# A mixer in three rounded products, and two modulation groups at other places

### What does this kernel compute?

```python
def first_block(x, c, ...):                      # 256 tokens of width 1024, fp32
    mod = silu(c) @ w_ada + b_ada                # 6 vectors of 1024: shift, scale, gate, twice
    h = modulate(rmsnorm(x, g_norm1), sh1, sc1)
    x = x + gt1 * hybrid_mixer(h, ...)
    h = modulate(rmsnorm(x, g_norm2), sh2, sc2)
    x = x + gt2 * hierarchical_moe(h, ...)       # 32 experts, top 2
    return rmsnorm(x, g_final)

def hybrid_mixer(h, ...):
    # glu, q, k, v, o, g_a, g_b are column blocks of h @ w_in (1024 wide lhs)
    u = layernorm(causal_dwconv(glu, conv_dw_w))      # 31 taps
    y_a = silu(u) @ w_conv_out
    hm = groupnorm(mlstm(q, k, v, i, f)) * sigmoid(o)
    y_b = hm @ w_m_out
    return (sigmoid(g_a) * y_a + sigmoid(g_b) * y_b) @ w_out

# second part: its 12 modulation vectors come from silu(c_2) @ ada_w_2 + ada_b_2
```

### What was edited?

The weights of w_in from tile 4 on, of conv_out, m_out and w_out are split in halves of the ring slot: ScalarE casts both halves, VectorE subtracts the first, GpSimd the second. The high half lies in ring_low at the next slot number, which therefore counts as a slot of its own in the plan (the items named high), and each product becomes three fp32r products. The left sides (hT, uT, hmT, the merged h) are split into high and low parts too. Modulation group 4 (items 16 to 19) is loaded behind w_out and read in the routing; group 5 (items 20 to 23) is loaded behind the last expert, ahead of a_qkv, and read between the last scatter and the norm. The taps of the convolution are cut at other points, and the sums of the modulation rows (add_rows) stand at other places.

```diff
-    after = [2, 3, 2, 3, 2, 3, 2, 3, 0, 0]
+    after = [2, 2, 2, 2, 1, 1, 1, 1, 0, 0]
...
         plan[f"w_in{j}"] = g
         g += 1
+        if j >= 4:
+            plan[f"high_in{j}"] = g
+            g += 1
...
-    for name, k in (("conv_out", 1), ("m_out", 1), ("w_out", 2), ("moe", 3 * NBLK), ("a_qkv", 6), ("ada6", 4), ("ada7", 4),
+    for name, k in (("conv_out", 1), ("high_conv", 1), ("m_out", 1), ("high_m", 1), ("w_out0", 1), ("high_w0", 1),
+                    ("w_out1", 1), ("high_w1", 1), ("ada4", 4), ("moe", 3 * NBLK), ("ada5", 4), ("a_qkv", 6), ("ada6", 4), ("ada7", 4),
...
+        def parts_of(name, n, kc=KC):
+            g = plan[name]
+            size = SLOT // 2
+            return tuple(v[:, z % NS, n * size:(n + 1) * size].rearrange("p (c n) -> p c n", c=kc // 2)
+                         for v, z in ((ring_low, g + 1), (ring_low, g), (ring, g)))
...
@@ first_late (SyncE, behind the experts)
-                for j in range(NS):
+                for j in range(4):
                     g = LATE + j
                     sp.wait_ge(ring_used, n0 + j - NS + 1)
+                    sp.dma_start(slot(g, 2, 2048), ada_source(20 + j)).then_inc(full_late[g % NS], 16)
+                for j in range(2):
+                    g = LATE + 4 + j
+                    sp.wait_ge(ring_used, n0 + 4 + j - NS + 1)
                     sp.dma_start(slot(g, KC, 512), kxn(a["a_w_qkv_2"][0])[:, :, j * 512:(j + 1) * 512])\
...
@@ GpSimd, between the stores of the modulation rows
+            def low_second(name, kc=KC):
+                s_ = SPLIT.index(name)
+                pool.wait_ge(in_high, 2 * s_ + 2)
+                high_, low_, w = parts_of(name, 1, kc)
+                pool.tensor_tensor(low_, w, high_.bitcast(F32), ALU.subtract).then_inc(in_low2, 1)
...
@@ TensorE
+            def split_products(name, outs, ts, hi, lo, kc=KC, c0=0, ready=None, last_use=True):
...
+                for hf in range(2):
+                    pe.wait_ge((in_low, in_low2)[hf], s_ + 1)
+                    w = parts_of(name, hf, kc)
+                    for y, zs in ((0, (0, 1)), (1, (0,))):
+                        for bank_, t in zip(banks, ts):
+                            for k in range(nk):
...
+                                for z in zs:
+                                    last = pe.matmul(bank_[:, :], (hi, lo)[y][:, nk * hf + k, t * P:(t + 1) * P],
+                                                     w[z][:, k, c0:c0 + 512], start=(hf == k == y == z == 0),
+                                                     stop=(hf == 1 and k == nk - 1 and y == 1))
...
+            partial(16, bank_of("slot", 1))
             norm_feature(1, h)
...
+            partial(17, bank_of("slot", 1))
             o = output("rank", 0)
...
+            partial(18, bank_of("slot", 1))
...
+            partial(19, bank_of("slot", 1))
             gate_up(0)
...
             late[0] = True
+            for n in range(20, 24):
+                partial(n, sc[0])
+            pe.wait_ge(row_done, 6)
             norm_feature(2, ysum)
...
@@ ScalarE, between its takes
+            def cast_in(name, n=None, kc=KC):
+                s_, g = SPLIT.index(name), plan[name]
+                act.wait_ge(ring_used, g + 1 - NS + 1)
+                wait_item(act, g)
+                for n in (range(2) if n is None else (n,)):
+                    high_, _, w = parts_of(name, n, kc)
+                    act.copy(high_, w).then_inc(in_high, 1)
...
@@ VectorE
+            def low_first(name, kc=KC):
+                dve.wait_ge(in_high, 2 * SPLIT.index(name) + 1)
+                high_, low_, w = parts_of(name, 0, kc)
+                dve.tensor_tensor(low_, w, high_.bitcast(F32), ALU.subtract).then_inc(in_low, 1)
...
             glu()
+            add_rows(1)
+            u_taps(0, 7)
             q_conv(0)
-            add_rows(1)
-            u_taps(0, 3)
+            u_taps(7, 12)
...
+            low_first("w_in4")
             q_conv(1)
-            u_taps(3, 9)
+            low_first("w_in5")
             add_rows(2)
-            u_taps(9, 14)
+            u_taps(12, 17)
+            low_first("w_in6")
+            u_taps(17, 22)
+            low_first("w_in7")
+            u_taps(22, 27)
+            low_first("w_in8")
+            u_taps(27, CONV_W)
             add_rows(3)
-            u_taps(14, CONV_W)
-            add_rows(4)
-            add_rows(5)
...
             subtract("a_qkv", 0)
+            wait_stored(dve, 4)
             add_sums(0)
+            add_rows(5)
```

More of the change, by code:

```diff
@@ L55, in stream_plan @@
 def stream_plan():
-    after = [2, 3, 2, 3, 2, 3, 2, 3, 0, 0]
-    assert 4 + sum(after) == 24
+    after = [2, 2, 2, 2, 1, 1, 1, 1, 0, 0]
+    assert 4 + sum(after) == 16
     plan = {"ada0": 0}
@@ L215, in build @@
         hmT = qpad[:, :, 0:S]
-        sga = h
+        ulo = mixr[:, 0:CC * S].rearrange("p (a b) -> p a b", b=S)
+        uhi = mixr[:, CC * UP:CC * (UP + S)].rearrange("p (a b) -> p a b", b=S)
+        mhi = mixr[:, CC * (UP + S):CC * (UP + 2 * S)].rearrange("p (a b) -> p a b", b=S)
+        mlo = mixr[:, CC * (UP + 2 * S):CC * (UP + 2 * S + QP)].rearrange("p (a b) -> p a b", b=QP)[:, :, 0:S]
+        sga = mod[:, 0:3:2, :]
         sgb = mod[:, 3:5, :]
@@ L305, in rows_at @@
         def rows_at(g):
-            return part[:, g % 2, :] if g < 6 else late_rows
+            return part[:, g % 2, :] if g < 5 else late_rows
         tmp = part
@@ L355, in build @@
         f_full, fs_done, f_done, facc_full = (sem(n) for n in ("f_full", "fs_done", "f_done", "facc_full"))
+        in_high, in_low, in_low2, lhs_high, lhs_low = (
+            sem(n) for n in ("in_high", "in_low_first", "in_low_second", "lhs_high", "lhs_low"))
         k_rstd, k_ready = sem("k_rstd"), sem("k_ready")
@@ L375, in wait_chunk @@
             eng.wait_ge({"act": ht_act, "dve": ht_dve}[who], n)
-        turned_rows = {0: 2, 1: 4, 2: 5, 3: 6, 4: 7, 5: 9, 6: 24, 7: 37, 8: 51}
-        ROWS_AFTER = {2: 1, 5: 2, 6: 3, 7: 4}
+        turned_rows = {0: 2, 1: 4, 2: 5, 3: 7, 4: 14, 5: 15, 6: 24, 7: 37, 8: 51}
+        ROWS_AFTER = {3: 1, 5: 2}
         HALF_NORMS = {1: 0, 4: 1, 5: 2, 6: 3, 7: 4}
@@ L387, in half_of @@
             return ring[:, g % NS, 2048 * (n % 2):2048 * (n % 2) + 2048].rearrange("p (c n) -> p c n", n=512)
-        LATE = plan["a_qkv"]
+        HIGH_SLOTS = [g for name, g in plan.items() if name.startswith("high")]
+        SPLIT = [f"w_in{j}" for j in range(4, 10)] + ["conv_out", "m_out", "w_out0", "w_out1"]
+        def parts_of(name, n, kc=KC):
[3 more added lines that the diff above has]
+                         for v, z in ((ring_low, g + 1), (ring_low, g), (ring, g)))
+        LATE = plan["ada5"]
         assert LATE % NS == (plan["moe"] + 3 * MAIN) % NS
@@ L395, in wait_item @@
             v = 16 * (n // NS + 1)
+            if g < LATE:
+                v -= 16 * len([z for z in HIGH_SLOTS if z <= g and z % NS == g % NS])
             if i is not None:
@@ L553, in _ @@
             for j in range(2):
-                g = plan["w_out"] + j
+                g = plan[f"w_out{j}"]
                 load(slot(g, KC, 512), kxn(a["w_out"][0])[:, :, j * 512:(j + 1) * 512], g)
+            for n in range(16, 20):
+                ada(n)
             gate = a["w_e_gate"][0].rearrange("e (p c) n -> e p (c n)", c=KC)
@@ L606, in _ @@
                 first_late(0)
+            for j in range(2, 6):
+                g = plan["a_qkv"] + j
+                load(slot(g, KC, 512), kxn(a["a_w_qkv_2"][0])[:, :, j * 512:(j + 1) * 512], g)
             for n in range(24, 32):
@@ L744, in _ @@
                 root(rstd[:, 0, t:t + 1], stat[:, 0, t:t + 1], stat2[:, 0, t:t + 1], D, RMS_EPS, rstd_done)
-            for g in range(6):
-                store_rows(g)
-                if g + 2 < 6:
+            def low_second(name, kc=KC):
[3 more added lines that the diff above has]
+                pool.tensor_tensor(low_, w, high_.bitcast(F32), ALU.subtract).then_inc(in_low2, 1)
+            for g in range(4):
+                if g == 2:
+                    low_second("w_in5")
+                if g == 3:
+                    low_second("w_in7")
+                    low_second("w_in8")
+                store_rows(g)
+                if g == 1:
+                    low_second("w_in4")
+                if g == 2:
+                    low_second("w_in6")
+                if g + 2 < 4:
                     load_bias(g + 2)
-                if g == 1:
-                    load_mod(0, 2)
-                    load_gain(2)
                 if g == 2:
@@ L757, in _ @@
                         pool.dma_start(pcol[:, z, :], src.rearrange("(p k) -> p k", k=KC)).then_inc(pcol_in, 16)
+            for name in ("w_in9", "conv_out", "m_out"):
+                low_second(name, KC if name == "w_in9" else CC)
             pool.wait_ge(hm_var, 1)
@@ L764, in _ @@
             pool.dma_start(rbias[:, NG:36], a["b_re"].broadcast_to([P, NE])).then_inc(wr_in, 16)
+            low_second("w_out0")
```

(158 more changed lines are left out.)

14 lines of the change are left out of this document (9 added, 5 removed).

### What did one profiled run look like?

One profiled execution on the slowest core, in us unless ns is written; L12 is line 12 of the kernel. 1 busy time (PEld: TensorE's weight loads), 2 busy tenths in 40 slices (PEclk: granted clock), 3 DMA queues, 4 the chain that ended last, 5 costly groups with the idle time before them and its releaser, 6 DMA issues.

```text
span 1506.2 us, 19427 instructions
## 1 busy us (share of the span) xinstructions
PE 1357.3 (90%) x7975; PEld 936.7 (62%) x7975; DVE 598.4 (40%) x993; ACT 394.0 (26%) x589; POOL 166.4 (11%) x212
## 2 busy tenths in 40 slices
PE   4989998869999888988997798799999997999997
PEld 2764454447554444444443585589999866799997
DVE  1137633243111111111111652756555575665555
ACT  1102032113000000000001444644333445443333
POOL 2000101011312311221130100000000030000000
PEclk8999999969999999999999899999999999999999
DMA  8998983314999999999999648354544757236530
GB/s 341 402 384 322 406 329 116 140 70 180 419 423 425 427 425 429 423 428 426 429 424 404 207 183 314 127 189 160 200 171 167 238 188 237 84 133 204 194 111 28
DMA packets 110679, 410.66 MB, mean 273 GB/s; under 512 B 5768, under 2 KB 50953, under 8 KB 85022
## 3 DMA queue, kind: packets, MB, share of 16 engines
q1 hardware_dynamic: 108046, 403.87, 68.8%
q0 software_dynamic: 2288, 4.93, 1.2%
q10 hardware_dynamic: 288, 1.05, 0.2%
HBM read 408.72 MB, written 1.12 MB: 272 GB/s over the span
## 4 chain that ended last, share of the span: by engine, by line
PE 65%; DMA 23%; DVE 7%; ACT 3%; issue 1%; SPq 0%; POOL 0%; DVEq 0%; ACTq 0%
DMA ring<-in_w_e_up 21%; PE bank L1428 15%; PE bank L1024 9%; PE bank L977 9%; PE bank L1469 8%; PE bank L1218 6%; PE bank L1015 4%; PE bank L929 3%; DMA ring<-in_w_in 2%; PE bank L1252 2%; PE bank L1230 1%; PE bank L886 1%; PE bank L1204 1%; PE bank L955 1%; ACT hT L1581 1%
## 5 line engine op out<-in xcount | busy, mean ns | idle before, releaser
L1218 PE MATMUL bank<-ring,hT 128*64 128x256 f32 x2048 | 231.5, 382 | 26.4 <-DMA ring<-in_w_e_up 14.9
L1218 PEld LDWEIGHTS bank<-ring,hT 128*64 128x64 f32 x2048 | 145.1, 137 | 103.0 <-DMA ring<-in_w_e_up 24.2
L1428 PE MATMUL bank<-h_high,w_high_part 128*128 128x256 f32 x640 | 181.2, 283 | 1.5 <-DVE ring_low L2503 1.5
L2503 DVE TENSOR_TENSOR ring_low<-ring,w_high_part 128x2048 fp32r<-128x2048 f32 x66 | 150.9, 2292 | 76.3 <-ACT w_high_part L1836 75.2
L1428 PE MATMUL bank<-h_high,ring_low 128*128 128x256 f32 x640 | 181.1, 283 | 0.0
L1428 PE MATMUL bank<-h_low,w_high_part 128*128 128x256 f32 x640 | 181.1, 283 | 0.0
L1252 PE MATMUL bank<-ring,phase 128*64 128x512 f32 x512 | 119.5, 603 | 22.9 <-DMA ring<-in_w_e_down 16.6
L1836 ACT CAST w_high_part<-ring 128x2048 fp32r<-128x2048 f32 x64 | 121.3, 1902 | 59.1 <-PE bank L1469 59.1
L1428 PEld LDWEIGHTS bank<-h_high,w_high_part 128*128 128x128 f32 x640 | 122.8, 192 | 2.6 <-DVE ring_low L2503 1.9
L1428 PEld LDWEIGHTS bank<-h_low,w_high_part 128*128 128x128 f32 x640 | 122.8, 192 | 0.7
L1428 PEld LDWEIGHTS bank<-h_high,ring_low 128*128 128x128 f32 x640 | 122.8, 192 | 0.0
(11 more groups left out here) (401 smaller groups left out, 1843.9 us busy)
## 6 DMA issues: line engine op xcount, KB each, us to landing
ring<-in_w_e_gate SPq DMA_DIRECT2D x32, 2048.0 KB, 24.2
ring<-in_w_e_up SPq DMA_DIRECT2D x32, 2048.0 KB, 23.3
ring<-in_w_e_down SPq DMA_DIRECT2D x32, 2048.0 KB, 23.2
ring<-in_ada_w SPq DMA_DIRECT2D x24, 2048.0 KB, 10.6
ring<-in_f_w_in SPq DMA_DIRECT2D x44, 1024.0 KB, 7.6
ring<-in_w_ada SPq DMA_DIRECT2D x12, 2048.0 KB, 15.7
ring<-in_f_w_out SPq DMA_DIRECT2D x22, 1024.0 KB, 5.6
ring<-in_w_in SPq DMA_DIRECT2D x10, 2048.0 KB, 15.3
```

The lines of the kernel that those rows point to most:

```text
L1218: last = pe.matmul(sc[0][64 * n:64 * n + 64, m * 256:(m + 1) * 256], xw[:, b % 2, k, :], s[:, k, n * 256:(n + 1) * 256], start=(k == 0), s ...
L1428: last = pe.matmul(sc[m][:, u * S:(u + 1) * S], w[z][:, k, u, :], (hhi, hlo)[y][:, k, :], start=(k == 0 and z == y), stop=(k == KC - 1 and ...
L2503: dve.tensor_tensor(unit(kind, g, ring_low), unit(kind, g), hi.bitcast(F32), ALU.subtract).then_inc(w_low, 1)
```

### How long did it take before?

| | |
|---|---|
| time, median of 3 | 1503.34 us |
| profiled execution | 1508.12 us, span 1506.2 us |
| TensorE busy (matmul) | 1357.3 us, 90% |
| VectorE busy | 598.4 us, 40% |
| ScalarE busy | 394.0 us, 26% |
| GpSimd busy | 166.4 us, 11% |
| DMA moved | 410.66 MB, mean 273 GB/s |

### What happened to the run time?

The kernel now needs 0.55% less time.

The changed kernel takes 1495.15 us (median of four runs, 1493.89 to 1496.44) against 1503.72 us for the kernel before (median of four). The ratio is 0.9945, with a 95% interval from 0.9927 to 0.9962: about 8.6 us faster.

What follows compares the result with a forecast made beforehand. TensorE was taken to be the path in the mixer, with VectorE full beside it and the DMA share at 1.02. Sum: 1503 - 30 + 3 + 13 = 1489, rounded up to 1490 us, range 1474 to 1504.

Steps and rivals of the forecast that it cites:

- 30 us gained in the mixer: Mixer: of 47 us saved by cheaper products and moved modulation items, only 30 us were counted as gained.
- three products (up to 33 us): Mixer, TensorE: 160 multiplications as three fp32r products, 0.67 us each where fp32 took 0.87, about 33 us less.
- eight modulation items less (14 us): Stretch up to the experts: eight modulation items leave it, 14 us more gained.
- a deduction for the splitting of the weights: Mixer: casts, subtractions, two ring slots per weight and later loads keep the gain at 30 us, not 47.
- 3 us given back in the routing: Routing: four moved items fit into TensorE's waits except the last and the row transposes, 3 us back.
- 13 us lost behind the experts: Behind the experts: four items land before the first a_qkv tile, delaying cast, subtraction and sums, 13 us on the path.
- the splits as a brake: Mixer, strongest counter-case: the split chain holds TensorE at every tile, gain only 8 us; with 21 us on the norm, 1519 us.
- Taps were counted only as load on VectorE: Mixer: the convolution taps keep VectorE while weights wait to be split; no size of their own.

### Why the time came out near the forecast while one of its steps failed

The forecast was 1490 us, between 1474 and 1504; measured were 1495.15. Direction and range held. The sum had three terms: 30 us gained in the mixer, by three products (up to 33 us) and eight modulation items less (14 us), with a deduction for the splitting of the weights; 3 us given back in the routing; 13 us lost behind the experts.

- **Main cause of the gain: less in TensorE's queue ahead of the convolution's layer norm, and a wait taken out of it.** The moved items alone, without the new order and in fp32 (the ring slots and the cuts of the taps as changed), bring 4.6 us of net time (1500.04 against 1504.68); at the layer norm they are 15.1 us ahead (199.93 to 184.81 us), at the first expert 19.6 (349.03 to 329.40), and behind the experts most of that goes again. The new order alone, put into the kernel before, brings 6.6 us (1498.05 against 1504.68): VectorE adds the rows of one modulation group, and does three taps, before the query convolution, and TensorE no longer waits 3.96 us for these rows. Both moves together, in fp32, took 1495.58 us against 1504.09, 8.5 us less, which is the gain of the whole change (8.6).
- **The step that failed: that three fp32r products in place of one in fp32 would turn a good part of 33 us of saved TensorE work into time.** With the items counted at 14 us, at least 16 of the 30 were to come from the products. With the mixer's products put back to fp32 and all else as changed, the kernel took 1495.58 us, against 1495.15: the products bring nothing measurable. The single product was costed rightly, a tile fell from 13.93 to 11.16 us. But its weights must be split first, and this made VectorE the engine that sets the pace: from 100 us to the layer norm of the convolution it was busy 76.58 of 82.30 us, where in fp32 it was busy 44.46 of 77.80, and TensorE waited 10.37 us there for VectorE's last tap. The norm's sums came 4.4 us later than in fp32, and the shorter products behind it won back little more than that: at the routing three products were 0.9 us ahead (294.26 against 295.16), at the first expert 0.9 us behind (322.40 against 321.51).
- **The forecast named the splits as a brake but mis-sized it, and missed one of its parts.** VectorE and GpSimd keep each other out: single taps of the convolution took up to 4.82 us, at a median of 0.476, while GpSimd subtracted. With both halves subtracted on VectorE no tap was over 0.482 us, and the time fell to 1488.27 us. The Trainium skill says this in "SBUF — State Buffer", section "Who interferes with whom": a VectorE instruction with two SBUF inputs contends with a GpSimd instruction that reads SBUF, and whichever comes second is blocked in full. The trace agrees: a tap that started at 157.06 us, within a GpSimd subtraction, ended at 161.86, 0.28 us after it. The same subtraction took 7.48 us, the longest of the ten, and VectorE's own two-input work had run for its first 3 us. With both halves on VectorE the products do bring time, 7.3 us against fp32 (1488.27 against 1495.58), though far less than 33: from 100 to 177 us VectorE was still busy 70.91 us, and TensorE still waited 7.65 us for its last tap.
- **The new order of rows and taps was not in the sum at all.** Taps were counted only as load on VectorE. With 6.6 us by itself, this term filled the place of the one that failed. The mixer's 26.6 us at the first expert lie near the 30 forecast by luck: in the traces the moved items alone are 19.6 us ahead there, not 14, with the new order 27.5 (321.51 us), and with three products 26.6.
- **The routing** gave back 2.9 us, where 3 were forecast, but only in part for the reason given. The lead is 26.6 us at the first expert, 25.5 at the second (370.32 us before, 344.87 after) and 23.7 at the third (381.25 before, 357.56 after). The last 1.8 us are not the reading of the moved items: the second expert's product took 8.81 instead of 7.06 us, at a granted clock of 0.80 where before it was 1.00, and with both subtractions on VectorE it took 7.13 us, at 1.00 again, with the items at the same place. So some 1.7 of the 6.9 us that this form is faster come from the clock; what made it fall in the other is not shown.
- **Behind the experts the mechanism was right, the size too small.** Forecast was that the first a_qkv tile, now loaded behind four modulation items, holds the experts' sums, because its cast and subtraction stand ahead of them in two queues, for 13 us. In the trace the lead falls from 24.4 to 13.4 us there, though the trace of before has some delay of its own in the last expert, so the loss is rather larger. With the cast and the subtraction put behind the sums the kernel took 1478.39 us, 16.8 us less than as changed. The traces have the same size: with that order the sums start 2.1 us behind the start of TensorE's last product for them, as changed 19.0. In the kernel before the subtraction came first too, but in its trace it did not hold the sums: behind it they still waited 1.62 us for TensorE.

So the change as a whole is two moves that help, one form of product that, with half of its subtractions on GpSimd, pays for itself and no more, and one queue order that takes back most of what the items gained. How much of the products' saving would come through if the weights also arrived earlier was not tried.

### What carries over to other kernels?

Splitting weights for cheaper products moves the work to the engines that split: count their busy time in that stage before counting TensorE's saving. Putting half of an elementwise job on GpSimd beside a full VectorE did not add an engine here, where both read two tiles from SBUF: seven of the ten GpSimd subtractions held a VectorE instruction for 3 to 4.8 us, and with all of them on VectorE the kernel was 6.9 us faster. When a load is moved ahead of another, look at what waits for the later one in each engine's queue, and put the work that needs no new data first: that reordering was worth 16.8 us here, more than the whole change.

### What did the runs show of the hardware?

A GpSimd subtraction of two 128x2048 tiles took 4.6 to 7.5 us (5.6 on average), VectorE's 2.29; the long ones were those with VectorE's two-input work within them. In the longest, that work ran until 157.15 us, which leaves 4.43 us of the 7.48. The exclusion also hit tiny instructions: behind the subtraction for the second w_out weight, a pair of 128x8 operations on VectorE, ahead of the residual, lasted 4.65 us and ended 0.10 us after GpSimd's subtraction.

```profile
263.57 4.91 POOL L782 TENSOR_TENSOR ring_low<-ring,ring_low 128x2048 fp32r<-128x2048 f32 x1 [6.30 <-ACT ring_low L1705]
263.93 4.65 DVE L2072 SCALAR_TENSOR_TENSOR mod<-mod 128x8 f32<-128x8 f32 x2
```
